# GpSimd's weight sums of the seven-product groups: one instruction of 512 columns in place of two of 256

## What was changed

In `sum_first`, GpSimd made S1 = (second piece, first half) + (second piece, second half), and S3 = (first piece, first half) - (second piece, first half), in two instructions of 256 columns each. Now each is one instruction of 512 columns. Waits and signals stay as they are: one signal at the end of each sum.

```diff
                 if g:
                     pool.wait_ge(fast_summed2, 2 * (g - 1) + S2_MADE)
                     pool.wait_ge(fast_split, 4 * (g - 1) + D_DONE)
-                for i in range(2):
-                    at = slice(256 * i, 256 * (i + 1))
-                    done = G.tensor_tensor(line[:, at], second[:, 256 * i:256 * (i + 1)], second[:, 512 + 256 * i:512 + 256 * (i + 1)], ALU.add)
-                done.then_inc(fast_summed, 1)
+                G.tensor_tensor(line[:, 0:512], second[:, 0:512], second[:, 512:SLOT], ALU.add).then_inc(fast_summed, 1)
                 pool.wait_ge(fast_summed, 2 * g + S1_MADE)
-                for i in range(2):
-                    at = slice(256 * i, 256 * (i + 1))
-                    done = G.tensor_tensor(second[:, at], first[:, at], second[:, at], ALU.subtract)
-                done.then_inc(fast_summed, 1)
+                G.tensor_tensor(second[:, 0:512], first[:, 0:512], second[:, 0:512], ALU.subtract).then_inc(fast_summed, 1)
```

## The computation

```python
def swiglu(h, w1, w3, w2):
    return (jax.nn.silu(h @ w1) * (h @ w3)) @ w2

def trunk(x, ...):
    h = jnp.concatenate([meta, x], axis=1)
    for l in range(DEPTH):
        hn = rms_norm(h, mix_norm_g[l])
        ...                                   # h = h + mixer(hn)
        h = h + swiglu(rms_norm(h, ffn_norm_g[l]), ffn_w1[l], ffn_w3[l], ffn_w2[l])
    return h[:, N_META:]
```

## The kernel as it stood

| | |
|---|---|
| median of 3 runs | 833.14 us (830.24 to 833.3) |
| profiled execution: time | 832.61 us |
| profiled execution: span of the slowest core | 830.6 us (core 0; the others 827.1 to 828.1) |
| TensorE matmul busy | 809.4 us, 97% of the span |
| VectorE busy | 526.3 us, 63% |
| ScalarE busy | 418.3 us, 50% |
| GpSimd busy | 346.3 us, 42%, 323 instructions |
| granted TensorE clock, core 0 / others | 0.985 / 0.990 to 0.991 |

### Its profile

The page is one execution under the profiler, slowest core; times in us unless marked ns, Lnnn a source line. Parts: engine busy times, 40 slices in busy tenths (PEclk is TensorE's granted clock), DMA queues, the critical chain, the costliest instruction groups (busy, mean ns, idle before and its releaser), DMA issues.

```text
span 830.6 us, 15031 instructions; the slowest of 8 cores (827.1 to 830.6 us)
## 1 busy us (share of the span) xinstructions
PE 809.4 (97%) x6086; PEld 775.9 (93%) x6086; DVE 526.3 (63%) x810; ACT 418.3 (50%) x669; POOL 346.3 (42%) x323
## 2 busy tenths in 40 slices
PE   7999999989999998999999999999999999999998
PEld 7999999989999998999999999999999988878886
DVE  4443465777735487898888887202232487689997
ACT  5532322536534343566666666322322476677885
POOL 2634464554326427554444443634484345110000
PEclk7999999989999999999999999999999999999999
DMA  8521222120003212233333333443222151999995
GB/s 250 171 80 52 77 69 85 52 77 1 1 27 102 93 36 76 80 105 106 114 98 112 100 105 97 138 121 122 86 94 98 54 176 51 287 336 334 340 322 179
DMA packets 29264, 101.78 MB, mean 123 GB/s; under 512 B 3362, under 2 KB 3618, under 8 KB 29090
## 3 DMA queue, kind: packets, MB, share of 16 engines
q1 hardware_dynamic: 28656, 99.46, 37.1%
q10 hardware_dynamic: 540, 1.37, 0.5%
HBM read 100.29 MB, written 0.52 MB: 121 GB/s over the span
## 4 chain that ended last, share of the span: by engine, by line
PE 67%; DVE 8%; ACT 3%; POOL 2%; issue 1%; DVEq 0%; ACTq 0%
PE PS L483 22%; PE PS L484 22%; PE PS L485 21%; POOL lo_ring L1677 2%; PE PS L788 1%; DVE lo_ring L1824 1%; DVE stat L2025 0%; DVE tmp_x L2107 0%; ACT hi_ring L1190 0%; DVE stat L2348 0%; PE PS L634 0%; DVE b_lo L2125 0%; DVE x_lo L1812 0%; DVE t_lo L2125 0%; DVE stat L2026 0%
## 5 line engine op out<-in xcount | busy, mean ns | idle before, releaser
L1190 ACT ACTIVATE hi_ring<-raw_ring 128x1024 fp32r<-128x1024 f32 (+1 forms) x100 | 102.6, 1033 | 193.6 <-PE PS L485 191.6
L1677 POOL TENSOR_TENSOR lo_ring<-raw_ring,hi_ring 128x256 fp32r<-128x256 f32 (+1 forms) x148 | 122.4, 858 | 114.8 <-ACT hi_ring L1190 110.3
L483 PE MATMUL PS<-x_hi,lo_ring 128*128 128x264 f32 x416 | 123.3, 296 | 5.5 <-POOL lo_ring L1677 2.9
L485 PE MATMUL PS<-x_hi,hi_ring 128*128 128x264 f32 x416 | 120.5, 290 | 0.0
L484 PE MATMUL PS<-x_lo,hi_ring 128*128 128x264 f32 x416 | 120.4, 289 | 0.0
L1671 POOL TENSOR_TENSOR lo_ring<-raw_ring,hi_ring 128x1024 fp32r<-128x1024 f32 (+1 forms) x33 | 77.0, 2337 | 99.5 <-ACT hi_ring L1190 99.5
L484 PE MATMUL PS<-u_lo,hi_ring 128*128 128x264 f32 x352 | 100.2, 285 | 0.0
L485 PE MATMUL PS<-u_hi,hi_ring 128*128 128x264 f32 x352 | 99.9, 284 | 0.0
L483 PE MATMUL PS<-u_hi,lo_ring 128*128 128x264 f32 x352 | 99.7, 283 | 0.0
L483 PEld LDWEIGHTS PS<-x_hi,lo_ring 128*128 128x128 f32 x416 | 80.4, 193 | 8.2 <-POOL lo_ring L1677 3.3
L2064 DVE TENSOR_TENSOR hT<-hT,PS 128x528 f32<-128x528 f32 x16 | 11.3, 704 | 121.1 <-PE PS L485 121.1
(11 more groups left out here) (325 smaller groups left out, 2383.7 us busy)
## 6 DMA issues: line engine op xcount, KB each, us to landing
raw_ring<-in_weights SPq DMA_DIRECT2D x126, 512.0 KB, 3.9
late_hi<-in_weights SPq DMA_DIRECT2D x24, 512.0 KB, 9.9
late_lo<-in_weights SPq DMA_DIRECT2D x24, 512.0 KB, 9.9
raw_ring<-in_weights SPq DMA_DIRECT2D x12, 384.0 KB, 3.1
hT<-in_hT SPq DMA_DIRECT2D x8, 264.0 KB, 7.3
key_table<-in_key_rope ACTq DMA_DIRECT2D x1, 1060.0 KB
y<-y_out SPq DMA_DIRECT2D x2, 256.0 KB, 2.1
line<-in_line_rope SPq DMA_DIRECT2D x1, 264.0 KB, 10.9
```

The costliest lines, as they stand in the source:

```text
L483: T.matmul(out, a_lo, b_hi, start=first, stop=False, skip_group_check=onto)
L485: return T.matmul(out, a_hi, b_hi, start=False, stop=last, skip_group_check=onto)
L1190: A.activation(parts_of(n)[0], raw_of(n), ACT.Copy).then_inc(w_rounded, 1)
L1677: done = G.tensor_tensor(parts_of(n)[1][:, at], raw_of(n)[:, at], parts_of(n)[0][:, at].bitcast(F32), ALU.subtract)
```

## On the chip

Run time went up by 0.55%.

The kernel became slower: 835.48 us median against 832.96 us, over 20 runs each. The ratio is 1.0055, with a 95% interval of 1.0039 to 1.0071, so between 3.2 and 5.9 us. Three executions that this ratio counts for the changed kernel (844.09 to 845.41 us) had two cores at a granted clock of 0.956 to 0.958 and none counted before had, so medians are also given over the executions with every core above 0.98: 835.4 us after (15) against 832.7 us before (16).

What follows compares the result with a forecast made beforehand. The prediction took TensorE to set the pace where the change acts, with GpSimd's 13 us saving falling almost wholly into idle time. The sum was 0 to -0.7 us, likeliest 832.8 us, between 829.5 and 835.5.

Steps and rivals of the forecast that it cites:

- TensorE sets the pace of the groups: From about 330 to 503 us TensorE is busy in every slice; from 325 to 515 us it waits once, 0.7 us.
- GpSimd saves 0.36 us an instruction, 13 us in all, into idle time: In the sums, 36 of 72 GpSimd instructions go, 0.7 us a group; nearly all of the saving falls into GpSimd's idle time.
- VectorE has 1.3 us a group to spare: VectorE, beside the GpSimd sums, is busy about 21.7 of 25 us, which leaves some 1.3 us a group.
- Running beside GpSimd costs VectorE 0.6 us a group: VectorE's 1024-column splits average 1416 ns against about 1230 undisturbed: 54 x 0.19 = 10 us, 0.6 us a group.
- The strongest way to a slower kernel: 512-column GpSimd instructions disturb VectorE 1.6 us a group, 0.3 beyond slack: plus 5.4 us, about 838.5; slower by over 0.5%: 0.07.
- the forecast of no measurable change: Likeliest case for the whole kernel: 832.8 us, between 829.5 and 835.5; chance 0.88 of staying within 0.5%.

## Afterwards

### Why the prediction was wrong, and what the time went into

The main cause: a VectorE instruction that reads both inputs from SBUF waits while a GpSimd sum is in progress, and one instruction of 512 columns holds it up for 1.11 us where 256 columns held it for 0.55 us. The longer stalls reach TensorE in three places. Groups are counted from 0, and the losses are means of the eight cores.

- In the odd groups two stalls, of VectorE's 264-column addition and of its split of the second weight slot, stand ahead of TensorE's third product, which needs that split. It had 1.0 to 1.5 us of room and came 0.1 us too late: 1.6 us in all.
- In the even groups after the first, a stall holds up VectorE's 1056-column multiply. ScalarE's rounding waits for it, and behind the rounding stands the copy that TensorE's fifth product needs. This chain had 0.03 to 0.58 us of room: 1.5 us in all, up to 0.9 us in one group.
- In the first group the split of the third slot took 2.31 us in place of 1.75, and the fifth product waited for it: 0.8 us.

From TensorE's first to its last product, the seven-product groups took 184.7 us in place of 180.9 us (mean of the cores). With the same two 512-column instructions, but the first started one VectorE split later, they took 180.9 us again, and with both sums in 128-column instructions 180.9 to 181.0 us.

- **TensorE sets the pace of the groups.** Right for the kernel before: no gap from 350 to 500 us. It says nothing about how near the next engine is.
- **GpSimd saves 0.36 us an instruction, 13 us in all, into idle time.** The direction was right and the idle time too, the size was not: 512 columns take 1.28 us at their shortest against 2 x 0.73 us, so the fixed part is 0.18 us an instruction, 6.6 us in all. The estimate took it from the means of two groups of split instructions. These means held waits, and each mixed two widths (256 with 192 columns, 1024 with 768). GpSimd's busy time on core 0 fell by far more, from 346.3 to 316.8 us, because its sums also waited less. None of this mattered for the end.
- **VectorE has 1.3 us a group to spare. This is the step that failed.** It was the average idle time of the engine (21.7 of 25 us busy), taken as if it could be spent anywhere. What counts is the room of one instruction before TensorE needs its result, by itself or through another engine. The tightest chain, through the multiply and ScalarE, had 0.03 us in its worst groups. The second slot's split of the odd groups had 1.0 to 1.5 us in core 0 (counted from the fourth). With the first sum alone in one instruction 0.4 to 1.0 us of that were left and the groups took 0.2 us longer; with the second sum alone they took 0.5 us longer, all of it in the even groups. With both the split was 0.1 us late in most odd groups, and the loss was 3.8 us. Neither half would have shown the danger.
- **Running beside GpSimd costs VectorE 0.6 us a group.** This was a mean over the 1024-column splits only. The worst ratio was on a short instruction: the 264-column addition took 0.97 us at its median where it needs 0.42. Its row showed two values, 0.42 and 0.97 us, and the step of 0.55 us between them was the price of one meeting with 256 columns. Doubled, it gives the 1.54 us that was measured.
- **The strongest way to a slower kernel** was a longer GpSimd instruction disturbing VectorE for longer, which is what happened. It was held to need 1.6 us more a group, so that VectorE's average idle time runs out, and got 7% together with all other ways to a slower kernel. VectorE's busy time on core 0 went from 526.3 to 532.2 us, 0.3 us for each of the 18 groups, and that was enough, because it fell ahead of two deadlines. That the price named, 5.4 us, is near the 3.8 us measured is luck: it came from 0.3 us beyond the slack in every group.

The median, 835.48 us, lies just inside the range that was forecast, 829.5 to 835.5 us. That does not bear out the forecast of no measurable change: the kernel is slower by more than its noise.

The Trainium skill, SBUF — State Buffer, "Who interferes with whom", says that a VectorE instruction with two SBUF inputs contends with a GpSimd instruction that reads SBUF, because its second input comes through a read interface that the two engines share, and that one with at most one SBUF input, outside certain faster modes, does not contend. The traces agree: the addition of two SBUF tiles took 0.42 us or up to 1.54 us, the one with a PSUM input 0.41 to 0.43 us each time, also when a sum was running beside it. The Trainium skill, SBUF — State Buffer, "SBUF: two separate sides", calls the sharing an exclusive lock, held for the whole instruction. Here the stall is 0.18 us shorter than the GpSimd instruction itself (1.11 against 1.28 us).

What stays open is how often a stall strikes in which group: it differs from core to core, with 0.6 to 2.3 us lost in the even groups after the first, and no run fixes it. The time of the whole kernel agrees with the groups: its loss is 3.2 us (estimated interval 2.4 to 4.0) over executions with every core above 0.98 of full clock, against 3.8 us in the groups.

### What to carry to other kernels

Do not read room from an engine's busy share. For each instruction that could be delayed, subtract its end from the start of what waits for it, follow this through other engines up to the one that sets the pace, and take the smallest of these differences. When GpSimd and VectorE worked side by side on SBUF here, the length of the single GpSimd instruction set the longest stall of VectorE, so joining instructions can lengthen a chain even though GpSimd gets done sooner; keep them short where VectorE is near a deadline, or start them where it is not. When two halves of a change cost next to nothing each, they may still use up the same room together.

### What the runs showed of the hardware

- The stall of VectorE follows the columns of the GpSimd instruction that it meets. It is 0.27 us for 128 columns (0.694 less 0.426), 0.55 us for 256 (0.97 less 0.42) and 1.11 us for 512 (1.537 less 0.424), about 2.15 ns a column.
- GpSimd's own shortest times are 0.45 us, 0.73 us and 1.28 us for the same widths. So each is about 0.18 us longer than the stall that it makes: the fixed part of a GpSimd instruction did not stop VectorE. This fits that 144 instructions of 128 columns, with 23 us more busy time of GpSimd from 350 to 500 us, did not disturb VectorE more than 72 of 256. Its busy time was even 6.4 us less, as it was hit more often (14 of 18 additions against 11 in core 0) but each time for half as long.
- VectorE gets in between two GpSimd instructions. No 1024-column split of the groups was held up for two of them in a row before: its longest was 1.78 us in any core, 0.55 us above its undisturbed 1.23 us. With 512 columns the longest was 2.31 to 2.34 us, by core.
- The waiting goes both ways. A 256-column sum took 0.73 us alone and up to 1.8 us beside VectorE. The joined sums waited less in all: on core 0 S3 takes 1.28 to 2.24 us for 512 columns, 1.37 us at the median, where two of 256 had taken 2.4 to 3.5 us together in all groups but the first.
